# Moving one PSUM copy of ScalarE behind a weight split, and two small VectorE sums from stage 18 to stage 20

**Profiler page.** How to read it: one execution, slowest core, us unless ns; L and a number is a source line. 1 busy time by engine, 2 the same in 40 slices (tenths; PEclk the granted TensorE clock), 3 DMA queues, 4 the chain that set the end, 5 groups by cost and what they waited for, 6 DMA issues and landing times.

```text
span 2078.0 us, 35496 instructions
## 1 busy us (share of the span) xinstructions
PE 2049.2 (99%) x12396; PEld 1769.5 (85%) x12396; DVE 795.5 (38%) x1792; ACT 1081.6 (52%) x1871; POOL 1579.4 (76%) x668
## 2 busy tenths in 40 slices
PE   8999999999999999999999999999999999999998
PEld 7888998888888898888888888788888889878886
DVE  3223744222322374422232246632233225663223
ACT  5445544445544553545454457655455446755553
POOL 7888746888888874688878876378887887547886
PEclk9999999999999999999999999999999999999999
DMA  7555533555555553455555554455555555454553
GB/s 250 188 190 177 183 113 127 189 190 189 176 191 183 177 181 112 133 192 186 188 180 184 186 192 139 161 167 185 189 192 173 183 191 176 143 174 156 187 191 112
DMA packets 100851, 362.31 MB, mean 174 GB/s; under 512 B 11808, under 2 KB 12448, under 8 KB 100640
## 3 DMA queue, kind: packets, MB, share of 16 engines
q1 hardware_dynamic: 100336, 359.97, 52.3%
q10 hardware_dynamic: 432, 1.22, 0.2%
HBM read 360.10 MB, written 1.05 MB: 174 GB/s over the span
## 4 chain that ended last, share of the span: by engine, by line
PE 95%; DVE 2%; issue 1%; ACT 1%; DMA 1%; ACTq 0%; SPq 0%; DVEq 0%; POOLq 0%
PE twin L591 31%; PE twin L595 19%; PE twin L653 9%; PE twin L655 9%; PE twin L654 9%; PE twin L593 4%; PE twin L594 4%; PE twin L708 1%; PE twin L637 1%; PE twin L638 1%; PE twin L639 1%; PE twin L765 1%; PE twin L771 1%; PE twin L782 1%; PE twin L838 0%
## 5 line engine op out<-in xcount | busy, mean ns | idle before, releaser
L561 POOL TENSOR_TENSOR wlo<-raw,whi 128x1024 fp32r<-128x1024 f32 x664 | 1579.2, 2407 | 483.0 <-ACT whi L1257 482.7
L1257 ACT CAST whi<-raw 128x1024 fp32r<-128x1024 f32 x664 | 677.5, 1051 | 76.4 <-PE twin L595 37.4
L595 PE MATMUL twin<-turned,wlo 128*128 128x256 f32 x1952 | 550.2, 282 | 0.0
L591 PE MATMUL twin<-turned,whi 128*128 128x512 f32 x1344 | 480.4, 400 | 1.2 <-DVE turned L1632 1.2
L591 PE MATMUL twin<-early,whi 128*128 128x512 f32 x1344 | 480.0, 398 | 0.5
L595 PE MATMUL twin<-early,wlo 128*128 128x256 f32 x1536 | 431.6, 281 | 0.0
L1692 DVE TENSOR_TENSOR twin<-twin,mix 128x512 f32<-128x512 f32 x168 | 117.5, 699 | 758.0 <-ACT mix L1316 758.0
L595 PEld LDWEIGHTS twin<-turned,wlo 128*128 128x128 f32 x1952 | 371.2, 190 | 3.3
L1316 ACT COPY mix<-twin 128x512 f32<-128x512 f32 x168 | 98.6, 587 | 438.9 <-PE twin L595 438.9
L591 PEld LDWEIGHTS twin<-turned,whi 128*128 128x128 f32 x1344 | 253.0, 188 | 63.8 <-issue 1.6
L591 PEld LDWEIGHTS twin<-early,whi 128*128 128x128 f32 x1344 | 252.4, 188 | 63.9 <-issue 2.0
(11 more groups left out here) (284 smaller groups left out, 2090.7 us busy)
## 6 DMA issues: line engine op xcount, KB each, us to landing
raw<-in_w_dram SPq DMA_DIRECT2D x680, 512.0 KB, 3.3
con<-in_con_dram ACTq DMA_DIRECT2D x1, 1113.5 KB, 6.2
x<-in_x_dram SPq DMA_DIRECT2D x2, 512.0 KB, 6.5
out_dram<-xs SPq DMA_DIRECT2D x4, 256.0 KB, 2.8
mix<-in_last_gain_dram SPq DMA_DIRECT2D x1, 512.0 KB, 4.3
par<-in_par_dram SPq DMA_DIRECT2D x2, 208.0 KB, 4.5
par<-in_par_dram SPq DMA_DIRECT2D x2, 154.0 KB, 3.2
con<-in_con_dram ACTq DMA_DIRECT2D x1, 64.0 KB, 4.3
```

The lines of the kernel that those rows point to most:

```text
L561: nc.gpsimd.tensor_tensor(wlo[:, place, :], raw[:, place, :], whi[:, place, :].bitcast(F32), ALU.subtract).then_inc(split_done, 1)
L591: pe.matmul(out, hi, both.rearrange("p c n -> p (c n)"), start=start and k == 0, stop=False, skip_group_check=True)
L595: mm = pe.matmul(out[:, 0:SEQ], lo, both[:, 0, :], start=False, stop=stop and k == KD - 1, skip_group_check=True)
L1257: nc.scalar.copy(whi[:, place, :], raw[:, place, :]).then_inc(hi_done, 1)
```

**Old kernel.**

| what | value |
|---|---|
| time, median of 3 runs | 2078.27 us (2077.46 to 2079.76) |
| time of the profiled execution | 2079.76 us |
| its span | 2078.0 us |
| granted TensorE clock, mean | 0.998 |
| PE busy | 2049.2 us (99%) |
| PEld (weight loads) | 1769.5 us (85%) |
| DVE | 795.5 us (38%) |
| ACT | 1081.6 us (52%) |
| POOL | 1579.4 us (76%) |
| chain that ended last | PE 95%, DVE 2%, issue 1%, ACT 1%, DMA 1% |

**Task.**

```python
def hybrid_mixer(h, w_in, pos_ck, w_ck1, w_ck2, pos_cv, w_cv1, w_cv2, w_out, cos, sin):
    proj = h @ w_in                       # (256, 1024) @ (1024, 2840)
    q_n, kv_n, gate_n, moba = jnp.split(proj, [512, 1280, 1304], axis=-1)
    ...
    # NSA: 8 heads of 64: compressed, selected and window attention, mixed by gates
    #   compress(k, pos, w1, w2):
    #       blocks = k[:, :, cidx, :] + pos     # 15 blocks of 32 tokens, step 16
    #       gelu(flat(blocks) @ w1) @ w2        # done for keys (ck) and values (cv)
    # MoBA: 8 heads of 64: causal softmax attention (one block of 256), q and k rotated
    ...
    return jnp.concatenate([o_nsa, o_moba], axis=-1) @ w_out
```

**Change tried.** In ScalarE's stage loop the threshold that picks the pairs whose sums are copied ahead of `split_hi` goes from 8 to 9, so in stage 20 the copy of pair 8 comes behind the split of that stage (weight slot 25) instead of ahead of it. In VectorE's stage loop the block sums of the values, `block_sums(1, "posv")`, two additions of 128x240, go from stage 18 to stage 20, where they come behind `moba_remainders(8)` and ahead of stage 21's rotation of M3.

```diff
@@ ScalarE, second_mixer
                     if c - 1 in SCORED:
                         pair_normal(SCORED[c - 1])
-                    if c in WEIGHED and WEIGHED[c] >= 8:
+                    if c in WEIGHED and WEIGHED[c] >= 9:
                         sums_kept(WEIGHED[c])
...
                     if c >= AHEAD and c != CMP_SCORED and c + ahead < MIX2 + AHEAD and FFN_SLOTS + c + ahead not in L.whole:
                         split_hi(L, FFN_SLOTS + c + ahead)
-                    if c in WEIGHED and sums_end(WEIGHED[c]) and WEIGHED[c] < 8:
+                    if c in WEIGHED and sums_end(WEIGHED[c]) and WEIGHED[c] < 9:
                         sums_kept(WEIGHED[c])
@@ VectorE, second_mixer
                     if c == 18:
                         block_sums(0, "posk")
+                    if c == 20:
                         block_sums(1, "posv")
```

**Estimate beforehand.** TensorE, busy 99% of the span, was taken to bound the kernel; late copy 1.0 + block sums 1.0 = 2.0 us per mixer, 2 x 2.0 = 4.0 us, 2078.3 + 4.0 = 2082.3 us, range 2080.9 to 2083.3.

**Outcome.** The kernel now needs 0.72% more time.

The changed kernel takes 2093.18 us (median of 4, 2092.97 to 2093.87) against 2078.43 us before: ratio 1.0072, 95% interval 1.0053 to 1.0089, slower by 14.75 us where 4.0 us were forecast. Its profiled execution took 2092.13 us, with a span of 2090.3 us, against 2079.76 us and 2078.0 us before.

The account below looks back on a forecast made before the run.

Parts of the forecast that it names:

- The chain has no slack: VectorE from remainder L2141 to rotation end L2092: no gaps, so any delay of L2141 or insertion behind it delays TensorE fully.
- The late copy costs 1.0 us for each mixer: ScalarE's copy L1509, moved behind one split L1257, comes 1.0 us later, and the remainder L2141 with it.
- The two sums cost 1.0 us for each mixer: Two of four block sums L2102 now stand between remainder L2141 and the rotation: another 1.0 us.
- the earlier split: ScalarE's split, a quarter microsecond earlier, feeds GpSimd, idle for 19 us, whose product is not needed before stage 25: no gain.
- The second wait, 0.47 us for the rotation of M3, stays as it is: TensorE's wait for L2092 before pair 11's scores stays 0.47 us, since both engines are late by the same.
- None is given back later: After the waits in both mixers, none of the 4.0 us returns, as the following work is TensorE's own.
- The strongest other side, slack in stage 18 that absorbs the delay: VectorE's 1.55 us gained in stage 18 and the earlier split start the chain earlier: 2078 or 2077 us; same 0.50, faster 0.03.

**Why the prediction was wrong.**

The prediction said: each mixer has a VectorE chain without a gap that ends TensorE's wait in stage 25, so any delay in it counts in full; the late copy adds 1.0 us, the two moved block sums add another 1.0 us, 4.0 us for two mixers, and none of it comes back: 2082.3 us. The kernel took 2093.18 us, 14.75 us more than before and outside the range of 2080.9 to 2083.3 us.

**The main cause.** The two block sums took 4.67 us in each mixer instead of 1.05 us, because they met GpSimd's weight splits; this held back TensorE by 3.6 us in each mixer, half of the whole loss. A block sum has both its inputs in SBUF, and so has a split. With GpSimd's splits there shortened to 8 of 1024 columns and all else as changed, the sums took 1.06 us and TensorE's wait was 2.6 us instead of 6.2 us. With the sums moved alone, they started 0.65 us ahead of the first split (1324.07 against 1324.72 us); the late copy pushed them behind its start (1324.65 against 1324.08 us), by delaying them 0.95 us and by letting ScalarE's split, and GpSimd's behind it, start a quarter of a microsecond earlier. That is why neither half of the change does it: the copy alone cost 3.2 us, the sums alone 2.0 us, both together 14.75 us.

- *The chain has no slack: right.* All that VectorE lost came out at TensorE. With the change, the chain was later by 0.94 us (the remainder's wait, 2.76 against 1.82 us), 1.0 us (the sums at their ordinary length) and 3.6 us (the collision, 4.67 - 1.05), together 5.5 us, and TensorE's wait grew from 0.68 to 6.22 us, by 5.5 us.
- *The late copy costs 1.0 us for each mixer: right for the chain.* Alone it made TensorE's wait 1.63 us instead of 0.68 us. The kernel lost 3.2 us with it, not 2.0 us; in the recorded execution a fall of the clock behind the second mixer's wait added 1.5 us.
- *The two sums cost 1.0 us for each mixer: the step that failed.* Their price was read in stage 18, where GpSimd stands idle for 19 us, and carried to a place where GpSimd works for 4.7 us. There they cost 4.6 us: the 1.0 us of the forecast and 3.6 us of being held. The prediction named the earlier split only as "no gain" and did not lay GpSimd's row over VectorE's new one. Moved without the late copy, the sums did add only 1.0 us to the wait.
- *TensorE's clock: a term that the sum did not have.* Behind the wait of 6.22 us it stood at half, the lower of its two levels, for 5.55 us in one mixer. From the weighted sum of pair 9 (L771) to the fifth L637 matmul of the following weight chunk took 5.71 us instead of 3.73 us, 2.0 us more; in the other mixer by the same reckoning 1.1 us. With twelve more matmuls, which kept TensorE busy through the wait, the clock stayed at its upper level there, and the kernel was 11.4 us slower than before. That is close to the lost time of the two chains, 2 x 5.5 = 11.1 us. Without them it was 14.75 us slower. The 3.3 us between the two are the estimate that the timings give for the clock; as their intervals overlap (1.0053 to 1.0089 and 1.0037 to 1.0071), the size is known only roughly.
- *The second wait, 0.47 us for the rotation of M3, stays as it is: wrong, and small.* In both mixers of the changed kernel it is gone; the slow matmuls ahead of it took its place.
- *None is given back later: wrong by about 1.3 us in the profiled executions.* Before, TensorE waited 2.7 us in all for the last step of the compressed values (L2134), after 1.4 us. How far this varies between executions of one kernel is not known.
- *The strongest other side, slack in stage 18 that absorbs the delay: it did not come.* In no run did the chain start earlier.

The profiled executions differ by only 12.4 us; the one before was the slowest of its four. The sum by the traces, 11.1 us of the chains + 3.1 us of the clock - 1.3 us given back = 12.9 us, is 0.5 us too much, which stays unassigned.

**What the profile of before already held.** L2054 multiplies four elements per partition, with all its operands in SBUF. Timelines of VectorE and of GpSimd of the kernel before:

```profile
1279.07 0.17 DVE L2054 TENSOR_TENSOR mix<-mix 128x4 f32<-128x4 f32 x1
...
1283.62 0.56 DVE L2054 TENSOR_TENSOR mix<-mix 128x4 f32<-128x4 f32 x1
...
1294.56 0.56 DVE L2054 TENSOR_TENSOR mix<-mix 128x4 f32<-128x4 f32 x1
```
```profile
1281.78 2.38 POOL L561 TENSOR_TENSOR wlo<-raw,whi 128x1024 fp32r<-128x1024 f32 x1 [3.13 <-ACT whi L1257]
...
1292.72 2.37 POOL L561 TENSOR_TENSOR wlo<-raw,whi 128x1024 fp32r<-128x1024 f32 x1 [3.60 <-ACT whi L1257]
```

The same tiny instruction takes 0.17 us or 0.56 us. The long ones end at 1284.18 and 1295.12 us, GpSimd's splits at 1284.16 and 1295.09 us. So it goes with all 16 executions of L2054: the ten that overlap a split end 0.02 to 0.03 us after it, the six others take 0.17 us. L2076, with one input in PSUM and one in SBUF, took 0.69 to 0.70 us in all its 14 executions, though ten of them overlap a split.

The block sums and splits of the changed kernel, one by one:

```profile
1324.65 2.17 DVE L2102 TENSOR_TENSOR mix<-mix,par 128x240 f32<-128x240 f32 x1
...
1326.73 2.58 DVE L2102 TENSOR_TENSOR mix<-mix,par 128x240 f32<-128x240 f32 x1
```
```profile
1324.08 2.38 POOL L561 TENSOR_TENSOR wlo<-raw,whi 128x1024 fp32r<-128x1024 f32 x1 [18.85 <-ACT whi L1257]
...
1326.42 2.55 POOL L561 TENSOR_TENSOR wlo<-raw,whi 128x1024 fp32r<-128x1024 f32 x1
```

The Trainium skill says on its page "SBUF — State Buffer", section "Who interferes with whom", that a VectorE instruction with two SBUF inputs contends with a GpSimd instruction that reads SBUF, that the pair of ports which they share is an exclusive lock, and that issue order decides who blocks. The traces agree: the first block sum ended 0.36 us after the first split did (1326.82 against 1326.46 us), the second 0.34 us after the second; and where the sums alone were moved and so issued first, they took 1.05 us and the two splits 4.90 us instead of 4.69 us. On the clock the Trainium skill's page "TensorE: Matmul & The Clock Gate", Part 1, says that it has only two levels and that idling brings the lower one; the granted clock of 1.00 ahead of the wait and 0.50 behind it agrees.

**What to carry to other kernels.**

Before an instruction is moved on one engine, lay its new stretch over the rows of the others, and take its price from a place where the same neighbours are at work: 1.05 us for two sums beside an idle GpSimd became 4.67 us beside a busy one. If an engine already waits somewhere in that stage, put the moved work ahead of the wait: with the same sums ahead of the remainder, in time that VectorE spent waiting for the copy, TensorE's wait was 1.63 us, as with the late copy alone, and the kernel 1.6 us slower than before. Two small delays in one chain aren't simply added where the first can push the second into another engine's work; test each half alone and both together.

**What the runs showed of the hardware.**

- Two VectorE additions of 128x240 with both inputs in SBUF took 1.04 to 1.06 us free of GpSimd's splits, 4.67 to 4.70 us among them. In the changed kernel each ended about 0.35 us after a split of 2.4 to 2.55 us.
- TensorE's clock fell also behind a short wait. With the late copy alone the wait was 1.63 us, and ahead of it TensorE had done 1.93 us of matmuls with 32 columns of weights. In the recorded execution it kept its clock through this in the first mixer and fell to 0.51 behind it in the second, where the four matmuls of L1100 took 1.13 us instead of 0.63 us. With the sums alone moved the wait was 1.65 us, and the clock did the same: kept in the first mixer, 0.50 in the second. The times of the kernel with the late copy alone spread over 7 us (2079.2 to 2086.2), those of the kernel before over 2 us (2078.05 to 2080.06). With the sums ahead of the remainder the wait was the same 1.63 us, and in the recorded execution the clock fell in neither mixer. Behind a wait of 2.09 us for the last step of the compressed values it kept its clock in the kernel before, and fell to half in the recorded execution with the twelve added matmuls. What decides it was not tried.
